# One stretch of projection per block, two modulation buffers, negated scores, and norms moved inside the attention

### Which function is being tuned?

```python
mod = silu(c) @ W_ada + b_ada                      # 6 x 1024 columns
x = LN(alpha * x + (1 + g_a) * Mixer(x * (1 + s_a) + b_a))
x = LN(alpha * x + (1 + g_f) * MoE(x * (1 + s_f) + b_f))

# Mixer: parts = u @ w_in; every branch is softmax(q k^T * scale + bias) v
# A: two maps per head, dense causal
p = softmax(s)                                      # s: q k^T * scale + bias, masked
w = p[:, :, 0] - lam * p[:, :, 1]
o = rms_norm(w @ v, subln_g) * (1.0 - lam_init)
# B: window 128 with a sink; C: three dilated groups, combined by their
# softmax denominators; D: the 256 best keys of an index score per query
merged = sum(sigmoid(gate_i) * (o_i @ w_branch_i))  # i = A, B, C, D
return merged @ w_out
```

### What does the change do?

- All projection steps of a block stand in one stretch behind the transposes of the next block; before, a third stood ahead of the value product, a third behind it and a third behind the extras. The extras (a modulation piece among them) stand behind the stretch.
- The modulation pieces are loaded into two buffers in turn, each two pieces ahead.
- Queries are scaled by a negative factor, and the bias tables are negated, so that VectorE's bias instruction gives the negated scores and their minimum; ScalarE takes the exponential with scale -1. The instruction that negated the maximum is gone.
- A block's `difference` in A stands behind the next block's bias.
- A's root and reciprocal and the first half of D's norm stand in D's blocks (175 to 185), the reciprocal in pieces of 256 columns; the last additions to the modulation columns stand in block 129, and three gate weights are loaded from block 178 on.

```diff
@@ -60,7 +60,7 @@
                 b = n if n < 16 else min(31, 16 + int(math.log(n / 16) / math.log(2048 / 16) * 16))
                 onehot[b, TAB_OFF[name] + x] = 1.0
             else:
-                mask[:, TAB_OFF[name] + x] = MASKED
+                mask[:, TAB_OFF[name] + x] = -MASKED
     blockones = np.zeros((P, P), np.float32)
     blockones[:64, :64] = blockones[64:, 64:] = 1.0 / 64
     tri = np.where(np.arange(P)[None, :] <= np.arange(P)[:, None], 0.0, MASKED).astype(np.float32)
...
@@ -188,6 +188,7 @@
 NORM_B_BLOCK = {37 + 4 * r: r for r in range(4)}
 COMBINE_BLOCK = {136 + 2 * r: r for r in range(12)}
 RMS_BLOCK = {164 + 2 * i: i for i in range(4)}
+NORM_D_BLOCK = {178: 0, 180: 1}
 COMBINE_ORDER = (0, 2, 1)
 
 
@@ -201,6 +202,8 @@
         yield "comb", COMBINE_BLOCK[g]
     if g in RMS_BLOCK:
         yield "rms", RMS_BLOCK[g]
+    if g in NORM_D_BLOCK:
+        yield "normD", NORM_D_BLOCK[g]
 
 
 def turns(g):
@@ -215,7 +218,7 @@
             order += list(extras(g)) + turns(A0)
         else:
             order += (turns(g + 1) if g + 1 < len(UNITS) else []) + list(extras(g))
-    order += [("normD", r) for r in range(4)]
+    order += [("normD", r) for r in (2, 3)]
     uses, counts = {}, [0, 0]
     turned_in_a = 0
     for n, key in enumerate(order):
...
@@ -308,7 +311,8 @@
 
 def q_scale(what):
 
-    return {"Aq": 32 ** -0.5, "Bq": 0.125, "C0q": 0.125, "C1q": 0.125, "C2q": 0.125, "Dq": 0.125}.get(what, 1.0)
+
+    return {"Aq": -32 ** -0.5, "Bq": -0.125, "C0q": -0.125, "C1q": -0.125, "C2q": -0.125, "Dq": -0.125}.get(what, 1.0)
 
...
@@ -330,6 +334,7 @@
 
         isel = sb("isel", [P, 4224])
         nb = sb("nb", [P, HALF])
+        spare = sb("spare", [P, S])
         ident = sb("ident_sb", [P, P])
         bones = sb("bones_sb", [P, P])
         iota = sb("iota_sb", [P, 16])
...
@@ -362,6 +363,9 @@
         block_slot = sb("block_slot", [P, NB], mybir.dt.int32)
         dest_idx = sb("dest_idx", [P, 2 * NT], mybir.dt.int32)
 
+        cst = nb[:, 0:192].rearrange("p (a g n) -> p a g n", a=2, g=3)
+        fac, fden = (nb[:, 192 + 96 * i:288 + 96 * i].rearrange("p (g n) -> p g n", g=3) for i in range(2))
+        fmax = nb[:, 384:416]
         vecs = nb[0:56, 0:P]
         lam_ones, lam_prod = nb[0:32, P:2 * P], nb[0:32, 2 * P:2 * P + 2]
         relt = nb[0:32, 260:284]
@@ -372,7 +376,7 @@
         ada_acc = oT_[:, 0, :, :].rearrange("p a s -> p (a s)")
         ada_front = [t4.rearrange("p a (b n) -> p (a b) n", n=HALF)
                      for t4 in (ring_[:, 0:4, :], ring_[:, 4:8, :], uT_[:, 0:4, :], uT_[:, 4:8, :])]
-        ada_piece = PT[:, 1, :].rearrange("p (k n) -> p k n", n=P)
+        ada_piece = [x.rearrange("p (k n) -> p k n", n=P) for x in (PT[:, 1, :], spare[:, :])]
 
 
         def weights(w):
...
@@ -419,7 +423,7 @@
         bm = attn_[:, 3:5, :]
         squares = [attn_[:, 5 - 3 * (i // 2), i % 2 * HALF:(i % 2 + 1) * HALF] for i in range(4)]
         comb_cols = [ring_[:, 6, i * HALF:(i + 1) * HALF] for i in range(2)]
-        norm_cols = [ring_[:, 4 + i // 2, i % 2 * HALF:(i % 2 + 1) * HALF] for i in range(4)]
+        norm_cols = comb_cols
 
         mrg = [attn_[:, d, :] for d in range(7)] + [isel[:, 3 * S:4 * S]]
         x1 = ring_
...
@@ -647,10 +651,11 @@
                 sp.wait_ge(stage_out[(n - 1) % 2], STAGED[n - 1])
 
             def ada_load(m):
-                if m:
-                    sp.wait_ge(turn_full, USE[("ada", m - 1)][0] + 1)
+                if m >= 2:
+                    sp.wait_ge(turn_full, USE[("ada", m - 2)][0] + 1)
                 c0 = 2 * D + m * P
-                sp.dma_start(ada_piece, t["w_ada"][0][:, c0:c0 + P].rearrange("(k p) n -> p k n", p=P)).then_inc(ada_in, 16)
+                sp.dma_start(ada_piece[m % 2], t["w_ada"][0][:, c0:c0 + P].rearrange("(k p) n -> p k n", p=P)
+                             ).then_inc(ada_in[m % 2], 16)
 
             def strip_load(H):
                 name, h, _, _, _ = UNITS[8 * H]
...
@@ -754,7 +760,15 @@
             sp.wait_ge(scores_ready, N_IDX)
             head(1)
 
+            def gate_weights(n):
+                b, d = "ABCD".index(BRANCH_ORDER[n // KT]), n % KT
+                c0 = COL["gate"] + b * D + d * P
+                sp.dma_start(graw[n % 4].rearrange("p (k n) -> p k n", k=KT),
+                             w_in[:, c0:c0 + P].rearrange("(k p) n -> p k n", p=P)).then_inc(g_in[n % 4], 16)
+
             for g in range(len(UNITS)):
+                if g in (178, 180, 182):
+                    gate_weights((g - 178) // 2)
                 for n in pieces_of_block(N_IDX + g - 1):
                     piece_out(n)
                 if g == A0:
@@ -763,9 +777,8 @@
                 for n in pieces_of_block(N_IDX + g):
                     for w in loads_after(n):
                         weight_load(w)
-                for m in range(1, 32):
-                    if g == 4 * m - 1:
-                        ada_load(m)
+                if g % 4 == 3 and g // 4 + 2 < 32:
+                    ada_load(g // 4 + 2)
                 for H in range(2, 24):
                     if H == 16 and g == 119:
                         head(16, "scores")
...
@@ -1063,13 +1068,13 @@
             def extra(kind, i):
                 if kind == "ada":
                     pe.wait_ge(piece_summed, i + 1)
-                    last = mm(turn_place((kind, i))[:, 0:1], ada_piece[:, 0, :], ones_col[:], start=True, stop=True)
+                    last = mm(turn_place((kind, i))[:, 0:1], ada_piece[i % 2][:, 0, :], ones_col[:], start=True, stop=True)
                 elif kind == "rms":
                     pe.wait_ge(sq_ready, i + 1)
                     last = mm(turn_place((kind, i)), bones[:], squares[i], start=True, stop=True)
                 else:
                     cols, ready, first = ((nb, cols_out, 0) if kind == "normB" else (comb_cols[i % 2], cols_out, 4)
-                                          if kind == "comb" else (norm_cols[i], cols_D, 0))
+                                          if kind == "comb" else (norm_cols[i % 2], cols_D, 0))
                     pe.wait_ge(ready, first + i + 1)
                     o = turn_place((kind, i))
                     for q in range(4):
@@ -1080,23 +1085,20 @@
             score(1)
             transpose_probs(0)
             for g in range(len(UNITS)):
-                since, after = FILL[N_IDX + g - 1], FILL[N_IDX + g]
                 if g + 2 < len(UNITS) and not A0 - 2 <= g < A0:
                     score(g + 2)
-                project(since + (after - since + 2) // 3)
                 weigh_values(g)
-                project(since + (2 * (after - since) + 2) // 3)
                 if g + 1 < len(UNITS) and g != A0 - 1:
                     transpose_probs(g + 1)
+                project(FILL[N_IDX + g])
                 for kind, i in extras(g):
                     extra(kind, i)
-                project(after)
                 if g == A0 - 1:
                     project(8 * len(PIECES))
                     score(A0)
                     score(A0 + 1)
                     transpose_probs(A0)
-            for i in range(4):
+            for i in (2, 3):
                 extra("normD", i)
             stand(pe, 1)
 
@@ -1323,8 +1325,8 @@
                 n = (k1 - k0) * P
                 for m in range(MAPS(g)):
                     a, col = first_map(g) + m, stat_col(g, m)
-                    act.wait_ge(biased, a + 1)
-                    fn(SR[:, a % 4, 0:n], SR[:, a % 4, 0:n], ACT.Exp, bias=negm[:, col:col + 1],
+                    act.wait_ge(scores_taken, a + 1)
+                    fn(SR[:, a % 4, 0:n], SR[:, a % 4, 0:n], ACT.Exp, scale=-1.0, bias=negm[:, col:col + 1],
                        accum_out=den[:, col:col + 1]).then_inc(probs_ready, 1)
 
             def copy_probs(g):
@@ -1354,8 +1356,7 @@
 
             def stats_to_memory(i):
                 act.wait_ge(probs_ready, 96 + 32 * i)
-                act.wait_ge(biased, 96 + 32 * i)
-                for st, stat in enumerate((mx, den)):
+                for st, stat in enumerate((negm, den)):
                     src = stat[:, 64 + 32 * i:96 + 32 * i]
                     dst = scratch["cst"][i, st]
                     if i == 0:
@@ -1398,18 +1399,19 @@
                     exps(A0)
                     exps(A0 + 1)
                     copy_probs(A0)
+                if g == 130:
+                    act.wait_ge(mod_ready, 2)
+                    for r, c0 in ((0, 16), (1, 40)):
+                        act.dma_start(scratch["gates"][r].rearrange("(k p) -> p k", p=P), modT[:, c0:c0 + 8],
+                                      allow_slow_non_contiguous=True).then_inc(gcols_out, 16)
+                if g == 175:
+                    act.wait_ge(ms_ready, 4)
+                    for pr in range(2):
+                        both = attn_[:, 5 - 3 * pr, :]
+                        fn(both, both, ACT.Sqrt, bias=epsc[:]).then_inc(rms_ready, 1)
                 if g == 132:
```

(132 more changed lines are left out.)

### What does the profiler show before the change?

The page is one execution under the profiler, slowest core; times in us unless marked ns, Lnnn a source line. Parts: engine busy times, 40 slices in busy tenths (PEclk is TensorE's granted clock), DMA queues, the critical chain, the costliest instruction groups (busy, mean ns, idle before and its releaser), DMA issues.

```text
span 2145.0 us, 23399 instructions
## 1 busy us (share of the span) xinstructions
PE 1772.4 (83%) x7771; PEld 1246.3 (58%) x7772; DVE 1103.6 (51%) x2189; ACT 642.4 (30%) x1467; POOL 306.5 (14%) x296
## 2 busy tenths in 40 slices
PE   2887698899898887688599999999992799999950
PEld 2567577676766655566488888886441444444420
DVE  5449987978887857843522333331545211111137
ACT  0333333333343345445212121210112222322322
POOL 0001032323232300153000000000000100000025
PEclk9997799999999977799799999999996799999975
DMA  8263556758658532211312121211220586765434
GB/s 288 68 164 73 146 162 180 191 145 226 165 157 169 136 94 81 72 40 50 62 50 69 50 69 50 69 37 43 78 81 17 179 284 227 261 205 198 145 118 156
DMA packets 260169, 271.11 MB, mean 126 GB/s; under 512 B 63080, under 2 KB 214432, under 8 KB 260032
## 3 DMA queue, kind: packets, MB, share of 16 engines
q1 hardware_dynamic: 239792, 215.30, 36.0%
q0 software_dynamic: 9184, 33.36, 5.2%
q10 hardware_dynamic: 11096, 21.20, 2.8%
HBM read 261.03 MB, written 63.57 MB: 151 GB/s over the span
## 4 chain that ended last, share of the span: by engine, by line
PE 39%; DMA 6%; DVE 3%; SPq 1%; issue 1%; ACT 1%; POOL 0%; POOLq 0%; DVEq 0%; ACTq 0%
PE pb L1219 8%; PE psS L1116 5%; PE psS L1115 5%; PE psS L1117 5%; PE psS L1170 5%; DMA oT<-in_w_exp_up 4%; PE psS L1236 4%; PE psT L1158 1%; DMA PT<-in_w_branch 1%; PE psT L1206 1%; PE psT L1129 1%; PE psT L1130 1%; PE pb L1130 1%; PE psT L1131 1%; PE pb L1131 1%
## 5 line engine op out<-in xcount | busy, mean ns | idle before, releaser
L1219 PE MATMUL pb<-oT,attn 128*128 x496 | 226.1, 610 | 17.9 <-DMA oT<-in_w_exp_up 17.8
L1327 ACT ACTIVATE SR<-SR,negm 128x128 f32<-128x128 f32 (+4 forms) x224 | 133.4, 596 | 269.9 <-DVE negm L1805 265.4
L1115 PE MATMUL psS<-uhi_r,ring_r 128*128 128x512 f32 x512 | 200.2, 391 | 5.4 <-DVE ring_r L1903 5.4
L1116 PE MATMUL psS<-uT_r,ring_r 128*128 128x512 f32 x512 | 200.1, 391 | 0.0
L1117 PE MATMUL psS<-uhi_r,ring_r 128*128 128x512 f32 x512 | 199.8, 390 | 0.0
L911 PE MATMUL pb<-uhi_r,ring_r 128*128 128x512 f32 x384 | 179.1, 466 | 9.8 <-DVE ring_r L1704 9.8
L1759 DVE MAX8 top<-isel 128x8 f32<-128x384 f32 (+5 forms) x192 | 170.5, 888 | 2.5
L1219 PEld LDWEIGHTS pb<-oT,attn 128*128 128x128 f32 x496 | 94.6, 196 | 128.6 <-issue 128.6
L1760 DVE MATCH_REPLACE8 isel<-top,isel 128x384 f32<-128x384 f32 (+5 forms) x192 | 168.2, 876 | 0.0
L912 PE MATMUL pb<-uT_r,ring_r 128*128 128x512 f32 x384 | 158.3, 412 | 0.0
L913 PE MATMUL pb<-uhi_r,ring_r 128*128 128x512 f32 x384 | 157.8, 411 | 0.0
(11 more groups left out here) (292 smaller groups left out, 3403.4 us busy)
## 6 DMA issues: line engine op xcount, KB each, us to landing
ring<-in_w_in SPq DMA_DIRECT2D x63, 512.0 KB, 3.9
oT<-in_w_exp_gate SPq DMA_DIRECT2D x31, 1024.0 KB
oT<-in_w_exp_up SPq DMA_DIRECT2D x31, 1024.0 KB
isel<-in_w_exp_down SPq DMA_DIRECT2D x31, 1024.0 KB
PT<-in_w_ada SPq DMA_DIRECT2D x32, 512.0 KB, 5.1
block_results<-attn ACTq DMA_DIRECT2D x31, 512.0 KB, 3.0
attn_r<-qk_leading SPq DMA_DIRECT2D x52, 256.0 KB, 5.2
attn_r<-qk_remaining SPq DMA_DIRECT2D x51, 256.0 KB, 5.8
```

What stands on the lines that cost most here:

```text
L1115: mm(o, whi, hi, start=(k == 0), stop=False)
L1116: mm(o, whi, lo, start=False, stop=False)
L1219: last = mm(pb[r][:], XT[:, r, k * P:(k + 1) * P], expert_w[:, slot, k * HALF:(k + 1) * HALF], start=(k == 0), stop=(k == KT - 1))
L1327: fn(SR[:, a % 4, 0:n], SR[:, a % 4, 0:n], ACT.Exp, bias=negm[:, col:col + 1], accum_out=den[:, col:col + 1]).then_inc(probs_ready, 1)
```

### How fast was the old version?

| what | value |
|---|---|
| time, median of 3 runs | 2145.07 us |
| profiled execution, its own time | 2146.95 us |
| span of the profile, mean granted TensorE clock | 2145.0 us, 0.912 |
| TensorE products, busy | 1772.4 us (83%) |
| VectorE, busy | 1103.6 us (51%) |
| ScalarE, busy | 642.4 us (30%) |
| GpSimd, busy | 306.5 us (14%) |

### What was predicted before the run?

TensorE and VectorE were both taken to be near their limit up to the end of attention. The terms 15 + 27 + 5 + 21 - 4 + 5 gave 69 us less, so 2076 us, range 2042 to 2112.

### Faster or slower?

Run time went down by 2.6%.

| | time, us | ratio to before |
|---|---|---|
| before | 2142.12 (median of 4, 2137.48 to 2146.6) | |
| changed | 2085.11 (median of 4, 2083.27 to 2087.5) | 0.9735, 95% interval 0.9708 to 0.9761 |

The account below looks back on a forecast made before the run.

Parts of the forecast that it names:

- The negation: VectorE's negation ahead of ScalarE's exponential, 34 us of work in all; about half should reach the end: 15 us gained.
- The modulation: TensorE's waits at modulation pieces, 21.9 us for GpSimd and 18.2 us for ScalarE; 27 of these 40 us go.
- The difference behind the next bias: In A, the 21.9 us wait for the exponentials goes, but TensorE gets the difference later; 5 us gained.
- The tail: Between last value product and gate product, reciprocals, multiplications and late weight loads; some 5.5 us stay, 21 us go.
- The norms' work among D's blocks: 16 us of A's norm now stand among D's last blocks, where VectorE is under half busy; 4 us back.
- One stretch of projection: One stretch in place of three saves restarts, first product of a triple 480 ns against 410; perhaps 5 us gained.
- The other side: Without projection between its products each block waits about 0.8 us more, 100 us over 128 blocks: 2176 us; slower 0.04.

### Why was the prediction right in its total and wrong in three of its steps?

The forecast was 2076 us (2042 to 2112), 69 us less; the kernel took 2085.11 us, 57.0 us less.

The main cause of the gain is the B and C stage, where the projection is spread over the blocks: it fell from 525.4 to 475.0 us. Three parts of the change share it about evenly. With TensorE's whole order put back alone that stage took 20.1 us more, with one modulation buffer in place of two 15.2 us more, and with the work of the removed VectorE instruction put back 15.0 us more. (Among three kernels with the same B and C code it took 475.0, 477.2 and 481.6 us, so each of these is good to some 6 us, and the changed kernel's own profile is the lowest of the three.) The granted clock of the stage also rose, from 0.94 to 0.97. No single put-back undid this (0.96 to 0.98), so the clock's share of the gain was not separated. The second cause is the tail before the first gate product, 27.1 to 4.9 us, of which 10.3 us were paid back in the D stage.

Step by step:

- **The negation, 15 us: the direction was right, the size too small.** With one VectorE instruction of 0.154 us per map put back, and ScalarE waiting for it, the kernel took 35.7 us more by the medians and 27.4 us more in the profiled executions, for 34.5 us of work. The forecast let about half of the work reach the end, as it took VectorE to be only partly on the path in B and C, where VectorE was 83% busy and TensorE 89%. Put back there, 19.7 us of work lengthened the stage by 15.0 us, and in A 9.9 us of work lengthened it by 9.8. Whether VectorE's time or the later start of the exponential cost it stays open.
- **The modulation, 27 us: right, as far as the runs resolve it.** With one buffer the kernel took 14.5 us more (2099.6). With the extras ahead of the last third of the projection it took 12.9 us more than with them behind it (2106.71 against 2093.77, measured on two chips; 8 us by the ratios to the kernel before). That is 27.4 us together by the medians and some 21 us by the ratios; by the B and C stage of single profiles it is 15.2 and 19.2 us. The two cured different waits of TensorE: 21.9 us for GpSimd's sums before, of which 17.5 us came back with one buffer and 0.5 us with the old order, and 18.2 us for ScalarE's copy, of which 3.6 us stood with one buffer and 22.2 us with the old order.
- **The difference behind the next bias, a gain of 5 us: wrong in sign.** With A's difference (the subtraction of its two maps) put back ahead of the bias the kernel took 2071.98 us, 13.1 us less than with the change as made. The wait for the exponentials did go, as forecast, but the new order closed a ring: VectorE's bias waits for TensorE's scores, these stand behind the transposes, and these wait for the difference, which VectorE makes only behind the bias before. VectorE waited 49.8 us for scores in A, and the stage took 153.9 us in place of 136.6. The granted clock there was also lower, 0.69 against 0.86, and how much of the 17.3 us is the clock was not separated. That the negation was gone hid the loss: A as a whole grew by only 4.4 us.
- **The tail, 21 us: right.** It shrank by 22.2 us.
- **The norms' work among D's blocks, 4 us back: right in kind, too small.** D grew from 104.4 to 114.7 us, and with the norms put back behind the last block it took 104.6 us. VectorE was under half busy there, but a reciprocal of 256 columns takes 1.75 us and its multiplication 0.48 us, and eight such pairs stand between biases in a short chain of scores, bias, exponential and transposes. Work fitted into idle time on such a chain is not free.
- **One stretch of projection, 5 us: not shown.** With the projection back in thirds the kernel took 2093.77 us, and the intervals of the two ratios overlap. The first products of a triple were 461 ns in thirds and 428 ns in one stretch, a saving of 14.3 us over both kinds of product, and it went into value products that wait 13.3 us more and transposes that are busy 6.9 us more. The forecast read its 5 us from 480 ns before; with the old order at a clock of 0.98 the same product took 466 ns, so part of the 480 was not the order.
- **The other side, an added 0.8 us per block from products that stand close together:** the forecast gave no row for this price. The effect exists, as those 13.3 us of waits, but at 0.1 us per block (13.3 over 128).

That the total came near is luck in part, as errors cancel: by the medians the negation was worth about 20 us more than forecast and the difference 18 us less, and D's stage paid 6 us more. The parts put back one at a time need not add up to the whole.

### What carries over to other kernels?

Before an instruction of one engine is moved behind the next step, follow who releases that step: if the path comes back through another engine's queue to the moved instruction, the saved wait can return larger (here 21.2 us of waits in A became 49.8). Don't discount work on an engine because its busy share is the smaller one: with VectorE 88% busy beside TensorE at 92% in B and C, 19.7 us of added VectorE work in pieces of 0.154 us still cost 15.0 us. Where one step waits for two engines in turn, each wait has its own cure: here a second buffer took the wait for GpSimd's sums, and other work of TensorE ahead of the step took the wait for ScalarE's copy.

### What did the runs show of the hardware?

In the kernel with A's difference put back ahead of the next bias, a VectorE instruction over 512 columns took 1.46 us beside a GpSimd sum that had started just before it:

```profile
802.10 1.26 POOL L1590 TENSOR_TENSOR oT<-oT 128x512 f32<-128x512 f32 x1
802.18 1.46 DVE L1818 TENSOR_SCALAR SR<-SR,rec 128x512 f32<-128x512 f32 x1
```

For the same width without GpSimd beside it the changed kernel has this row:

```profile
811.93 0.49 DVE L1818 TENSOR_SCALAR SR<-SR,rec 128x512 f32<-128x512 f32 x1
```

The long one ends 0.28 us behind GpSimd's instruction (803.64 against 803.36), as if it had stood until that was done. The Trainium skill, page "SBUF — State Buffer", section "SBUF: two separate sides", says that the two engines share a port pair for VectorE instructions in a mode that uses both pairs of ports or with two inputs in SBUF, and that the one which starts first holds it for the whole instruction while the other blocks; by that rule, the trace agrees.

TensorE's granted clock in A was 0.69 in the changed kernel and 0.86 with the difference put back first, and it showed in the rows. In the changed kernel 14 value products took 3.22 us in A and 1.71 us near the end of D, about the two levels of 1.2 and 2.4 GHz:

```profile
793.29 3.22 PE L1064 MATMUL pb<-PT,attn 128*64 128x128 f32 x14 [0.35 <-ACT PT L1340]
```

```profile
978.89 1.71 PE L1064 MATMUL pb<-PT,attn 128*64 128x128 f32 x14 [1.02 <-ACT PT L1340]
```

The Trainium skill, page "TensorE: Matmul & The Clock Gate", section "What's actually happening", says that the throttled state is the default and that activity releases it. The totals of these traces don't order the clocks that way. In A TensorE was idle for 43.1 of 154.0 us in the changed kernel at a clock of 0.69, for 43.1 of 137.0 us with the difference put back first at 0.86, and for 40.2 of 150.0 us before at 0.73. The highest clock goes with the largest idle share. What made the difference between these clocks stays open.
